# Sums of squares of the head pairs on separate row groups, and their roots on 128 rows

### Which function is being tuned?

```python
def l2_normalize(x):
    xf = x.astype(jnp.float32)
    return xf * lax.rsqrt(jnp.sum(jnp.square(xf), axis=-1, keepdims=True) + EPS)

def rms_norm(x, g):
    xf = x.astype(jnp.float32)
    y = xf * lax.rsqrt(jnp.mean(jnp.square(xf), axis=-1, keepdims=True) + EPS)
    return (y * g.astype(jnp.float32)).astype(x.dtype)

    q = l2_normalize(q.reshape(bsz, t, GDN_HEADS, GDN_DK)) * (GDN_DK ** -0.5)
    k = l2_normalize(k.reshape(bsz, t, GDN_HEADS, GDN_DK))
    ...
    y = rms_norm(o, gdn_norm) * jax.nn.silu(zf)
```

### What does the change do?

The sums of squares get their own group of 32 rows each: product c writes rows 32c to 32c + 31 of the bank with `window(0, 32)`, a left operand of 32 columns of which the first is 1, so the sum stands in row 32c and the other 31 rows are zero. Each product starts and stops by itself. Everything that follows works on all these rows: `lr`, `lrh`, `lrl` and `lt3` have 128 rows in place of 8, the read from the bank, the root and `newton` run on 128 rows for q and k and on 64 for the output, and the spreads have inputs of 128 and 64 rows and pick row 32c. The scale `C_RSQ` stands in rows 0 to 63 (q) and 64 to 127 (k). The tiles start at the same addresses and take as many bytes of a row as before. No instruction is added, removed or moved on any queue; their shapes change.

```diff
-    c[0:2, C_RSQ] = 128 ** -0.5
-    c[2:4, C_RSQ] = 1
+    c[0:64, C_RSQ] = 128 ** -0.5
+    c[64:128, C_RSQ] = 1
...
-        lrl, e = place("lrl", [8, T], F32R, taken["krT"][0] + 4 * T)
-        lr, e = place("lr", [8, 2, T], F32, taken["krT"][0])
+        lrl, e = place("lrl", [P, T], F32R, taken["krT"][0] + 4 * T)
+        lr, e = place("lr", [P, 2, T], F32, taken["krT"][0])
...
-        lrh, _ = place("lrh", [8, T], F32R, o)
-        lt3, o = place("lt3", [8, T], F32, o)
+        lrh, _ = place("lrh", [P, T], F32R, o)
+        lt3, o = place("lt3", [P, T], F32, o)
...
-                    nc.scalar.activation(lr[0:4, 1], lr[0:4, 0], ACT.Sqrt).then_inc(S("row_sqrt"), 1)
+                    nc.scalar.activation(lr[:, 1], lr[:, 0], ACT.Sqrt).then_inc(S("row_sqrt"), 1)
...
-                    nc.scalar.activation(lr[0:2, 1], lr[0:2, 0], ACT.Sqrt).then_inc(S("row_sqrt"), 1)
+                    nc.scalar.activation(lr[0:64, 1], lr[0:64, 0], ACT.Sqrt).then_inc(S("row_sqrt"), 1)
...
-                    V.tensor_scalar(lr[0:4, 0], bank("l2r")[0:4, 0:T], 1.0, EPS, ALU.mult, ALU.add).then_inc(S("a_read"), 1)
+                    V.tensor_scalar(lr[:, 0], bank("l2r")[:, 0:T], 1.0, EPS, ALU.mult, ALU.add).then_inc(S("a_read"), 1)
                 if k == 16:
-                    newton(4, 2 * b + 1, consts[0:4, C_RSQ], "row_rstd")
+                    newton(P, 2 * b + 1, consts[:, C_RSQ], "row_rstd")
...
-                    V.tensor_scalar(lr[0:2, 0], bank("osr")[0:2, 0:T], 1.0 / P, EPS, ALU.mult, ALU.add).then_inc(S("a_read"), 1)
+                    V.tensor_scalar(lr[0:64, 0], bank("osr")[0:64, 0:T], 1.0 / P, EPS, ALU.mult, ALU.add).then_inc(S("a_read"), 1)
                 if k == 44:
-                    newton(2, 2 * b + 2, 1.0, "row_rstd")
+                    newton(64, 2 * b + 2, 1.0, "row_rstd")
...
-                        i = mm(p_[0:4, 0:T], window(c, 4), lsq[:, c, :], start=c == 0, stop=c == 3)
+                        i = mm(p_[32 * c:32 * c + 32, 0:T], window(0, 32), lsq[:, c, :], start=True, stop=True)
...
-                        spread_row(f"lb{c}_{b}", 4, c, lrh[0:4], lrl[0:4])
+                        spread_row(f"lb{c}_{b}", P, 32 * c, lrh[:], lrl[:])
...
-                        i = mm(p_[0:2, 0:T], window(hh, 2), osq[:, hh, :], start=hh == 0, stop=hh == 1)
+                        i = mm(p_[32 * hh:32 * hh + 32, 0:T], window(0, 32), osq[:, hh, :], start=True, stop=True)
...
-                        spread_row(f"ob{hh}_{b}", 2, hh, lrh[0:2], lrl[0:2])
+                        spread_row(f"ob{hh}_{b}", 64, 32 * hh, lrh[0:64], lrl[0:64])
```

### What did one profiled run look like?

One profiled execution on the slowest core, in us unless ns is written; L12 is line 12 of the kernel. 1 busy time (PEld: TensorE's weight loads), 2 busy tenths in 40 slices (PEclk: granted clock), 3 DMA queues, 4 the chain that ended last, 5 costly groups with the idle time before them and its releaser, 6 DMA issues.

```text
span 1492.4 us, 26962 instructions
## 1 busy us (share of the span) xinstructions
PE 1482.2 (99%) x9284; PEld 1221.2 (82%) x9284; DVE 814.0 (55%) x1596; ACT 880.6 (59%) x2836; POOL 216.6 (15%) x111
## 2 busy tenths in 40 slices
PE   9999999999999999999999999999999999999998
PEld 7877777867878778778777777778777999999998
DVE  5854444555455563555554555635433766787543
ACT  5545667686566675576855666755766454344332
POOL 3001111111131111111222111111312000000000
PEclk9999999999999999999999999999999999999999
DMA  9542315632245433255322463332644465555551
GB/s 284 169 116 36 77 44 125 157 82 61 63 99 135 114 81 73 60 127 135 83 61 61 101 151 80 63 68 61 162 106 121 149 211 206 168 171 176 185 183 58
DMA packets 263714, 173.92 MB, mean 117 GB/s; under 512 B 165464, under 2 KB 212088, under 8 KB 263448
## 3 DMA queue, kind: packets, MB, share of 16 engines
q1 hardware_dynamic: 263266, 171.94, 44.2%
q10 hardware_dynamic: 318, 0.33, 0.1%
HBM read 132.63 MB, written 6.74 MB: 93 GB/s over the span
## 4 chain that ended last, share of the span: by engine, by line
PE 96%; DVE 2%; ACT 1%; issue 0%; POOL 0%; DVEq 0%; ACTq 0%
PE ps L1991 17%; PE ps L1993 16%; PE ps L1992 16%; PE ps L2400 5%; PE ps L2401 5%; PE ps L2402 5%; PE ps L2031 2%; PE ps L2012 2%; PE ps L2084 2%; PE ps L2348 2%; PE ps L2349 2%; PE ps L2085 2%; PE ps L2086 2%; PE ps L2350 2%; PE ps L2150 2%; PE ps L2162 1%
## 5 line engine op out<-in xcount | busy, mean ns | idle before, releaser
L846 ACT ACTIVATE ksq<-ps 128x128 f32<-128x128 f32 x1024 | 268.9, 277 | 304.8 <-PE ps L1993 303.1
L1991 PE MATMUL ps<-ukh,cTh 128*128 128x512 f32 x1024 | 418.5, 409 | 0.3 <-DVE cTl L1233 0.3
L1993 PE MATMUL ps<-ukh,cTl 128*128 128x512 f32 x1024 | 401.3, 392 | 0.0
L1992 PE MATMUL ps<-ukl,cTh 128*128 128x512 f32 x1024 | 400.0, 391 | 0.0
L700 POOL TENSOR_TENSOR rk<-kss,mhalf 128x32 f32<-128x32 f32 x32 | 179.5, 5609 | 502.8 <-DVE kss L1659 502.8
L1991 PEld LDWEIGHTS ps<-ukh,cTh 128*128 128x128 f32 x1024 | 192.5, 188 | 55.4 <-issue 17.3
L1993 PEld LDWEIGHTS ps<-ukh,cTl 128*128 128x128 f32 x1024 | 192.2, 188 | 43.1
L1992 PEld LDWEIGHTS ps<-ukl,cTh 128*128 128x128 f32 x1024 | 192.9, 188 | 34.3
L846 ACT ACTIVATION_READ_ACCUMULATOR ksq<-ps 128x1 f32 x1024 | 211.6, 207 | 0.0
L834 ACT ACTIVATE cTr<-turned 128x1024 uint16<-128x1024 uint16 x126 | 173.6, 1378 | 9.6 <-PE ps L2015 6.9
L1035 ACT ACTIVATE wh<-wraw 128x2048 fp32r<-128x2048 f32 x44 | 84.3, 1916 | 131.7 <-PE ps L2402 127.2
(11 more groups left out here) (501 smaller groups left out, 2697.9 us busy)
## 6 DMA issues: line engine op xcount, KB each, us to landing
clat<-cache_mla SPq DMA_DIRECT2D x128, 256.0 KB, 2.6
wraw<-w_in SPq DMA_DIRECT2D x16, 1024.0 KB, 5.2
wraw<-w_up SPq DMA_DIRECT2D x16, 1024.0 KB, 5.4
wraw<-w_down SPq DMA_DIRECT2D x16, 1024.0 KB, 5.1
braw<-w_in SPq DMA_DIRECT2D x24, 512.0 KB, 4.0
crope<-cache_mla SPq DMA_DIRECT2D x128, 32.0 KB, 2.4
sst<-state_gdn SPq DMA_DIRECT2D x32, 128.0 KB, 3.2
gdn_sample<-sst SPq DMA_DIRECT2D x32, 128.0 KB, 2.1
```

The costliest lines, as they stand in the source:

```text
L846: i = nc.scalar.activation(ksq[:, P * h:P * h + P], ps[:, k % 3, P * h:P * h + P], ACT.Square, accum_out=kss[:, n // 4 % 2, n % 4, 4 * hal ...
L1991: mm(out, cTh[:, n % 2, c], ukh[:, c, cols], start=c == 0, stop=False)
L1992: mm(out, cTh[:, n % 2, c], ukl[:, c, cols], start=False, stop=False)
L1993: i = mm(out, cTl[:, n % 2, c], ukh[:, c, cols], start=False, stop=c == 3)
```

### How long did it take before?

| | |
|---|---|
| median of 3 runs | 1494.56 us (1494.31 to 1494.81) |
| the profiled execution | 1494.17 us, span 1492.4 us |
| granted TensorE clock | 0.999 of 2.4 GHz |
| TensorE busy | 1482.2 us (99%) |
| VectorE, ScalarE busy | 814.0 us (55%), 880.6 us (59%) |
| GpSimd busy | 216.6 us (15%) |
| chain that ended last, on TensorE | 96% |

### What was predicted before the run?

TensorE's own queue was taken to set the end. Savings of 5.2 (q and k sums), 1.7 (output sums) and 2.8 us (spreads), together 9.7, took the median from 1494.56 to 1484.9 us, range 1483.9 to 1488.1.

### Did it help?

Run time went down by 0.67%.

The changed kernel takes 1484.41 us (median of 6 runs, 1483.69 to 1484.91) against 1494.43 us (6 runs, 1493.63 to 1495.03) on the same chip: a ratio of 0.9933, 95% interval 0.992 to 0.9946. The forecast was 1484.9 us with a range of 1483.9 to 1488.1 and faster as the likeliest sign.

What follows compares the result with a forecast made beforehand.

Steps and rivals of the forecast that it cites:

- The rival in which something else becomes late: Split key operands or weights behind the pairs become late by as much as TensorE gains: 1494.5 us, chance 4%.
- Both terms: Sums over q and k (L2108) save 5.2 us, sums over the output (L2205) 1.7 us, over four pairs.
- the 3.8 of the row: Front's sums of squares (L1915) on four row groups: 3.6 us of records in 0.95 us, 3.8 times.
- The second rival: The sums don't overlap and only the spreads gain 2.8 us: 1491.8 us, chance 4%.
- the term: Eight q and k spread places save 2.8 us, bounds 2.5 and 3.0; the output's spreads count 0.
- The two steps that I named: Steps into a q or k spread and between the two key products after it fall to about 0.22 and 0.23 us.
- the two windows: Last key product before a spread to second after: 1.34 us with 4 rows, 0.92 with 128 in the front.
- the half ones: Two q and k spread places, pairs 0 and 3, behind an already narrow product: 0.20 us each, not 0.40.
- The rows on the passage in the 64-row spreads: Gate spreads of 64 rows pay 0.33 us between the two key products after them, as 4-row ones do.
- The first rival: The widened spreads give nothing, so only 6.9 us go: 1487.7 us, chance 8%.
- margins shrink little: Margins between root chain and spread (4.1 us for q and k in pair 0) shrink little; 0 to 0.2 us new waiting.
- the slower rival: Roots on 128 rows take longer and TensorE waits at eight spread groups: 1508.9 us if the chain doubles, chance 3%.

Runs made afterwards that it cites:

- the first experiment: The changed kernel with the q and k spreads cut to the 64 rows that hold the wanted row, in place of 128: 1487.2 us.
- the last kernel: The changed kernel with the output's sums on all four row groups and the output's and all sixteen gate spreads on 128 rows: 1478.28 us.

### Why was the prediction right?

**What bounds the kernel.** TensorE's queue, and nothing behind it: 10.0 us out of the attention part, 10.0 off the median, the same 0.35 us not busy. The rival in which something else becomes late fell. The median lies 0.5 us under the forecast: 0.3 because the spreads gave more than their term, and 0.1 because the forecast started from 1494.56 us, and the kernel before has a median of 1494.43 over six runs.

**The sums.** Both terms came out as forecast (5.2 and 1.7 us). Taking as the model, down to its remainder, was what made them exact. Eight records of 0.225 us, 1.8 us in a row, now stand in 0.56 - 0.08 = 0.48 us in pair 0 and in 0.50 to 0.51 us in the others: 3.5 to 3.8 times, near the 3.8 of the row. The second rival fell with that. It is more than the 3.07 that the Trainium skill gives for four row tiles (TensorE: Matmul & The Clock Gate, section "Part 3: Packing small matmuls — row/col tiling").

**The spreads.** The mechanism was right, the term a little small: 3.1 us for 2.8, just over its own upper bound of 3.0. The two steps that I named, into the spread (0.32 against 0.22) and behind the first key product after it (0.34 against 0.23), are half of the 0.40; the other half lies in the spread's own first and last step (0.23 and 0.21 against 0.12). That half was in the difference of the two windows, so the sum did not suffer. What the windows of two key products missed stands behind them: from the second key product to the twelfth it is 338.01 to 340.32, ten steps of 0.231 us, before, and 336.87 to 339.14, 0.227, after. So a whole place is worth 0.43 us, and the half ones were worth 0.27 (pair 0) and 0.20 (pair 3). The slower steps are no part of the passage: behind the 64-row spreads of the first experiment, which pay all of it, they are 0.229 us in the mean of the eight places. Why they differ stays open.

The rows on the passage in the 64-row spreads were right as well: the output's kept 0.34 us until they, too, got 128 rows. The first rival, that rows are free, fell in two experiments. The rule of the Trainium skill behind it (same page, section "Why this matters for your kernels": 32 rows take the time of 128) holds for the steps between the spread's own products, 0.12 us with 4 rows and with 128, but not for its place among others. Another page of the Trainium skill has a sentence that would explain the passage: "Changing tiling mode (not just tile) drains the TensorE" (TensorEngine Tiling (Array Packing), section "Key Properties"). It gives no price, and no run here shows a drain as such; the runs put the way in and out at 0.4 us, whatever makes it. A change of shape is not the only thing that brings such a step: behind plain fp32 products of 128 rows and columns (L2162), the second key product comes 0.32 us after the first in the kernel before (565.09 to 565.41). A product of 96 rows between key products pays nothing in the changed kernel, so this count does not leave the full shape:

```profile
627.47 0.40 PE L1993 MATMUL ps<-ukh,cTl 128*128 128x512 f32 x1
627.71 0.39 PE L2077 MATMUL ps<-umask,kst 96*128 96x512 f32 x1
627.94 0.39 PE L1991 MATMUL ps<-ukh,cTh 128*128 128x512 f32 x1
628.17 0.40 PE L1992 MATMUL ps<-ukl,cTh 128*128 128x512 f32 x1
```

**What lies beside.** Root chains cost the same on 128 rows, within 13 ns for the reciprocal, and no new wait appeared. One sentence was wrong without harm: that margins shrink little. In pair 0 the q and k margin went from 4.1 to 2.9 us, since ScalarE and VectorE do not follow each microsecond that TensorE gains (counted from the first key product, the chain ends only 0.1 us earlier and the spread starts 1.3 us earlier):

```profile
329.50 0.43 DVE L1134 TENSOR_TENSOR lrl<-lr,lrh 128x264 fp32r<-128x264 f32 x1
...
332.85 0.39 PE L2058 MATMUL ps<-lrh,idr 128*128 128x264 f32 x1
```

The kernels with longer roots show what it would have cost with less room, and that my price for the slower rival was too low: each microsecond over the margin costs at least one, VectorE's lateness is paid again at the weight loads, the page and the bank, and behind the longest of these waits stood 3.4 us of half clock.

### What carries over to other kernels?

Where one engine's queue is full, look at the distance from start to start on both sides of every small product between large ones: here a product of few rows (2 to 64) cost its own steps and another 0.4 us for the way into its shape and back, and zero rows that filled it up to 128 took that away and cost TensorE nothing. Products of few columns show the same steps into and out of them (0.32 and 0.34 us at the output's sums). Small sums that must be narrow anyway belong on different row groups of a bank, where a round of four records cost what one record costs (0.225 us). Before taking more out of the queue, read the margins of what feeds it; in the last kernel 0.65 us of 5.3 came back as waits.

### What had not been expected of the hardware

An idle TensorE of 1.5 us in the attention part was followed by 3.4 us at half clock (0.50 of the full 2.4 GHz) in both profiles that had it, which cost 1.6 us more, about as much as the wait; an idle stretch of 1.2 us there, and one of 1.7 us in the front, had no such sequel. Behind spreads of 4, 64 and 128 rows key products took 0.2315, 0.2289 and 0.2273 us a step for the ten steps from the second on, in the mean of the eight places of q and k; the first two pay the same passage.
